# A two-layer decoder trunk: router by token in two parts, affine steps on another engine, row counts read earlier

### What is the reference?

```python
def reference(...):
    h = x
    for layer in range(2):
        y = mixer_ab(h, ...) if layer == 0 else short_conv_mixer(h, ...)
        h = layer_norm(ALPHA * h + y, ln_g[layer, 0], ln_b[layer, 0])
        y = memory_cross_attention(h, mem, ...)          # 4 heads, 256 memory tokens
        h = layer_norm(ALPHA * h + y, ln_g[layer, 1], ln_b[layer, 1])
        y = grouped_moe(h, router_w, router_b, w_gate[layer], w_up[layer], w_down[layer])
        h = layer_norm(ALPHA * h + y, ln_g[layer, 2], ln_b[layer, 2])

def grouped_moe(...):                                     # 16 experts in 4 groups, D_EXPERT 512
    scores = softmax(xt @ router_w)
    sel = scores + router_b
    group = argmax(sum of the two best sel in each group)
    idx = the two best experts of that group by sel
    wts = scores at idx, divided by their sum
    y = sum over e of gates[:, e] * (silu(xt @ w_gate[e]) * (xt @ w_up[e])) @ w_down[e]
```

### What was edited?

- `ln_h` of sublayers 0 and 2 moves from GpSimd to VectorE: for sublayer 0 to the end of the attention steps, for sublayer 2 ahead of layer 1's mixer output. That of sublayer 1 becomes `scale_residual`, four VectorE operations in the first expert pair.
- `gain_scale` stays on GpSimd and goes from ahead of the attention's `y` steps to behind the last `hT`; the load of the gains that it scales is issued after `hn_high` of tile 0.
- The router makes logits by token, tile by tile, with the tokens as the stationary side; tile 0's product stands before tile 1's `hT`. `route_t` and two small steps go; exponentials and their sum come straight from PSUM on ScalarE.
- Each engine reads the count of rounds after the first pair, not after the last.
- Scattered results come half by half of the features, and the last pair finishes one half of its down product before the other begins.
- The last normalization and the stores go by halves.

```diff
@@ -89,7 +89,10 @@
             out += [("hT", l, s, t, g) for g in range(2)]
-        return out + [("ln_h", l, s, t) for t in range(2)]
+        return out
+
+    def residual(l, s):
+        return [("ln_h", l, s, t) for t in range(2)]
 
@@ -99,7 +102,7 @@
                 ("xn", l, 2), ("xp", l, 2), ("y_first", l, 1, 0, 0), ("xn", l, 3), ("xo", l, 2), ("xp", l, 3),
-                ("y_first", l, 1, 1, 0), ("xo", l, 3)]
+                ("y_first", l, 1, 1, 0), ("xo", l, 3)] + residual(l, 0)
 
@@ -111,8 +114,9 @@
             return [("hT", l, s, t, g) for g in range(2)] + [("hn_low", l, t)] * (s == 1)
-        return ([("gain_scale", l)] * (s == 1) + [("y", l, s, 0, 0), ("y", l, s, 1, 0)] + ln(0) + [("y", l, s, 0, 1)] + hT(0)
-                + [("y", l, s, 1, 1)] + ln(1) + list(between) + hT(1) + [("ln_h", l, s, t) for t in range(2)] * (s != 1))
+        first_routed = [("route", l, 0)] * (s == 1)
+        return ([("y", l, s, 0, 0), ("y", l, s, 1, 0)] + ln(0) + [("y", l, s, 0, 1)] + hT(0) + [("y", l, s, 1, 1)] + ln(1)
+                + first_routed + list(between) + hT(1) + [("gain_scale", l)] * (s == 1))
 
@@ -147,8 +151,8 @@
 
-    a += projected_normed(0, 1, ("xk", 1, 0)) + [("route", 0), ("route_t", 0), ("route_soft", 0), ("xk", 1, 1),
-                                                 ("route_top", 0), ("weights", 0), ("place", 0)] + [("ln_h", 0, 1, t) for t in range(2)]
+    a += projected_normed(0, 1, ("xk", 1, 0)) + [("route", 0, 1), ("route_soft", 0), ("xk", 1, 1),
+                                                 ("route_top", 0), ("weights", 0), ("place", 0)]
 
@@ -156,10 +160,9 @@
     y = projected_normed(1, 0, ("xv", 1, 0, 0), ("xv", 1, 0, 1), ("xv", 1, 1, 0))
-    b += y[:1] + x_split("mem", 1) + y[1:] + [("xv", 1, 1, 1)] + x_split("xq", 1)
+    b += residual(0, 2) + y[:1] + x_split("mem", 1) + y[1:] + [("xv", 1, 1, 1)] + x_split("xq", 1)
     b += cross(1) + projected_normed(1, 1)
-    b += [(kind, 1) for kind in ("route", "route_t", "route_soft", "route_top", "weights", "place")]
-    b += [("ln_h", 1, 1, t) for t in range(2)]
+    b += [("route", 1, 1)] + [(kind, 1) for kind in ("route_soft", "route_top", "weights", "place")]
 
...
@@ -735,9 +735,11 @@
             for t in range(NT):
-                sp.wait_ge(*at(DVE, ("last", t)))
-                sp.dma_start(out[0].rearrange("(t p) d -> p t d", p=P)[:, t, :], h[:, t, :]).then_inc(stored, 16)
-            sp.wait_ge(stored, 16 * NT)
+                for half in range(2):
+                    c = slice(half * BANK, (half + 1) * BANK)
+                    sp.wait_ge(*(at(DVE, ("last", t)) if half else (half_ready, t + 1)))
+                    sp.dma_start(out[0].rearrange("(t p) d -> p t d", p=P)[:, t, c], h[:, t, c]).then_inc(stored, 16)
+            sp.wait_ge(stored, 32 * NT)
 
@@ -822,20 +824,6 @@
                     done(nc.gpsimd.tensor_scalar(gain[:], gain[:], ALPHA, None, ALU.mult))
-                elif kind == "ln_h":
-                    _, l, s, t = step
-                    pool.wait_ge(*at(DVE, ("ln_norm", l, s, t)))
-                    pool.wait_ge(gain_in, 32 * (3 * l + s + 1))
-                    if s == 1:
-
-                        pool.wait_ge(*at(DVE, ("place", l)))
-                        pool.wait_ge(*at(POOL, ("gain_scale", l)))
-                        link(nc.gpsimd.tensor_scalar(h[:, t, :], h[:, t, :], lnm[:, t, 0:1], lnm[:, t, 2:3],
-                                                     ALU.subtract, ALU.mult))
-                        link(nc.gpsimd.tensor_tensor(h[:, t, :], h[:, t, :], gain[:, 0, :], ALU.mult))
-                    else:
-                        link(nc.gpsimd.tensor_tensor(h[:, t, :], hn[:, t, :], gain[:, 0, :], ALU.mult))
-                    done(nc.gpsimd.tensor_tensor(h[:, t, :], h[:, t, :], gain[:, 1, :], ALU.add))
             assert own[0] < 4096
@@ -893,8 +881,7 @@
 
-                        for t in range(NT):
-                            act.wait_ge(*at(POOL, ("ln_h", l, 1, t)))
+                        act.wait_ge(residual_scaled, l + 1)
                     for half in range(2):
...
@@ -958,6 +945,10 @@
                         done(nc.scalar.activation(hn_high[:, t, :], hn[:, t, :], ACTF.Copy))
+                        if t == 0:
+
+                            act.wait_ge(*at(DVE, ("ln_h", l, 0, NT - 1)))
+                            gains(l, 1)
                     elif kind == "gates":
@@ -1109,20 +1100,20 @@
                         done(ins)
+                        if (l, hd) == (1, 0):
+
+                            act.wait_ge(*at(DVE, ("ln_h", 0, 2, NT - 1)))
+                            gains(1, 0)
                     elif kind == "xo":
...
                                                   ACTF.Copy))
-                        if hd == 0:
-
-                            for t in range(NT):
-                                act.wait_ge(*at(POOL, ("ln_h", l, 0, t)))
-                            gains(l, 1)
-                    elif kind == "route_soft":
-                        _, l = step
-                        act.wait_ge(*at(DVE, ("route_t", l)))
-                        done(nc.scalar.activation(sc, lg, ACTF.Exp))
-                        if l:
+                    elif kind == "route":
+                        _, l, t = step
+                        act.wait_ge(*at(DVE, step))
+                        done(nc.scalar.activation(sc[:, t, :], psum(step)[:, 0:E], ACTF.Exp, bias=top_logit[:, t:t + 1],
+                                                  accum_out=exp_sum[:, t:t + 1]))
+                        if (l, t) == (1, 1):
 
@@ -1136,10 +1127,6 @@
                                                   ACTF.Copy))
-                        if (half, m) == (1, 1):
-                            for t in range(NT):
-                                act.wait_ge(*at(POOL, ("ln_h", 0, 2, t)))
-                            gains(1, 0)
                     else:
@@ -1204,9 +1191,20 @@
 
+                def scale_residual():
+
+                    dve.wait_ge(*at(POOL, ("gain_scale", l)))
+                    for t in range(NT):
+                        ins = V.scalar_tensor_tensor(h[:, t, :], h[:, t, :], lnm[:, t, 0:1], gain[:, 0, :], ALU.subtract, ALU.mult)
+                    link(ins)
+                    for t in range(NT):
+                        ins = V.scalar_tensor_tensor(h[:, t, :], h[:, t, :], lnm[:, t, 2:3], gain[:, 1, :], ALU.mult, ALU.add)
+                    ins.then_inc(residual_scaled, 1)
+                    dve.wait_ge(residual_scaled, l + 1)
+
                 def add_out(p):
                     for i in range(4):
-                        t, half = i // 2, i % 2
+                        t, half = i % 2, i // 2
                         dve.wait_ge(scatter_done, turn(l, p, 4, i))
@@ -1231,7 +1229,9 @@
                     V.tensor_tensor(hid_in, silu, ps[:, U_BANK, :], ALU.mult).then_inc(hid_out, 1)
-                    if not first(p):
+                    if first(p):
+                        scale_residual()
+                    else:
                         add_out(p - 1)
@@ -1252,15 +1252,13 @@
                 pair(0, False, 0)
-                for t in range(NT):
-                    dve.wait_ge(*at(POOL, ("ln_h", l, 1, t)))
+                dve.wait_ge(rounds_known, l + 1)
+                nr = dve.value_load(rounds[0:1, 0:1], min_val=1, max_val=4)
                 with dve.Fori(0, BATCHES - 1) as q:
...
                 add_out(PAIRS - 1)
-                dve.wait_ge(rounds_known, l + 1)
-                nr = dve.value_load(rounds[0:1, 0:1], min_val=1, max_val=4)
                 with dve.If(nr > 1):
...
@@ -1534,11 +1532,19 @@
                         dve.wait_ge(last_in, 32)
-                        link(V.scalar_tensor_tensor(hn[:, t, :], h[:, t, :], lnm[:, t, 0:1], last_gain[:, 0, :],
-                                                    ALU.subtract, ALU.mult))
+                        for half in range(2):
+                            c = slice(half * BANK, (half + 1) * BANK)
+                            ins = V.scalar_tensor_tensor(hn[:, t, c], h[:, t, c], lnm[:, t, 0:1], last_gain[:, 0, c],
+                                                         ALU.subtract, ALU.mult)
+                        link(ins)
                         dve.wait_ge(*at(POOL, ("ln_rstd", 1, 2, t)))
-                        done(V.scalar_tensor_tensor(h[:, t, :], hn[:, t, :], lnm[:, t, 2:3], last_gain[:, 1, :],
-                                                    ALU.mult, ALU.add))
+                        for half in range(2):
+                            c = slice(half * BANK, (half + 1) * BANK)
+                            ins = V.scalar_tensor_tensor(h[:, t, c], hn[:, t, c], lnm[:, t, 2:3], last_gain[:, 1, c],
+                                                         ALU.mult, ALU.add)
+                            if half == 0:
+                                ins.then_inc(half_ready, 1)
+                        done(ins)
                     elif kind == "hn_low":
```

(74 more changed lines are left out.)

### Where does the old version spend its time?

How to read it: one execution, slowest core, us unless ns; L and a number is a source line. 1 busy time by engine, 2 the same in 40 slices (tenths; PEclk the granted TensorE clock), 3 DMA queues, 4 the chain that set the end, 5 groups by cost and what they waited for, 6 DMA issues and landing times.

```text
span 1043.1 us, 13603 instructions
## 1 busy us (share of the span) xinstructions
PE 960.8 (92%) x5428; PEld 635.6 (61%) x5428; DVE 448.5 (43%) x789; ACT 256.8 (25%) x395; POOL 131.4 (13%) x84
## 2 busy tenths in 40 slices
PE   6999899999999999999989899999995999999884
PEld 5999885499956634343434799679843443434331
DVE  2875674555324412222324675375445232323206
ACT  3544337234312101010101334123311110101000
POOL 4400410040020600000000500040100600000000
PEclk9999999999999999999999899999997999999998
DMA  9945001455356599999999946408266599999991
GB/s 305 380 148 201 27 1 52 153 178 183 133 231 241 223 383 398 426 427 427 425 428 396 333 161 215 149 7 328 110 270 254 221 370 430 423 426 424 427 416 43
DMA packets 63256, 281.00 MB, mean 269 GB/s; under 512 B 5388, under 2 KB 7620, under 8 KB 42724
## 3 DMA queue, kind: packets, MB, share of 16 engines
q1 hardware_dynamic: 60288, 273.72, 66.3%
q10 hardware_dynamic: 2820, 6.40, 1.7%
q0 software_dynamic: 96, 0.14, 0.2%
HBM read 279.20 MB, written 1.05 MB: 269 GB/s over the span
## 4 chain that ended last, share of the span: by engine, by line
PE 71%; DMA 13%; DVE 9%; ACT 3%; issue 3%; SPq 1%; POOL 0%; DVEq 0%; POOLq 0%; ACTq 0%
PE ps L1687 37%; PE ps L1781 13%; DMA ring<-in_moe_w_down 12%; PE ps L1790 10%; PE ps L1693 3%; PE ps L2101 2%; DVE ring_low L1558 2%; PE ps L1698 2%; PE ps L2088 2%; DMA ring<-in_ab_w_in 1%; ACT split L1093 1%; DVE split L1552 1%; ACT arena L891 1%; SPq L630 1%; DVE arena L1216 1%
## 5 line engine op out<-in xcount | busy, mean ns | idle before, releaser
L1687 PE MATMUL ps<-split 128*128 128x256 f32 x1312 | 239.1, 285 | 7.4 <-DVE split L1552 3.3
L1687 PEld LDWEIGHTS ps<-split 128*128 128x128 f32 x1312 | 203.7, 191 | 10.1 <-issue 5.1
L1781 PE MATMUL ps<-ring,hT 128*64 128x512 f32 x640 | 167.6, 592 | 0.0
L1687 PE MATMUL ps<-split,ring_low 128*128 128x256 f32 x496 | 140.7, 284 | 0.0
L1790 PE MATMUL ps<-ring,arena 128*64 128x512 f32 x512 | 117.5, 610 | 21.4 <-DMA ring<-in_moe_w_down 15.3
L1558 DVE TENSOR_TENSOR ring_low<-ring,split 128x2048 fp32r<-128x2048 f32 (+1 forms) x41 | 97.2, 2374 | 54.9 <-ACT split L1093 54.9
L1781 PE MATMUL ps<-arena,hT 128*64 128x512 f32 x384 | 111.2, 592 | 0.0
L1781 PEld LDWEIGHTS ps<-ring,hT 128*64 128x64 f32 x640 | 56.6, 137 | 69.7 <-issue 68.9
L1233 DVE TENSOR_TENSOR arena<-arena,ps 128x512 f32<-128x512 f32 x16 | 17.3, 1079 | 183.9 <-PE ps L1781 183.9
L1687 PEld LDWEIGHTS ps<-split,ring_low 128*128 128x128 f32 x496 | 95.0, 191 | 0.0
L1093 ACT ACTIVATE split<-ring 128x2048 fp32r<-128x2048 f32 x41 | 78.0, 1910 | 65.5 <-PE ps L1687 58.4
(11 more groups left out here) (275 smaller groups left out, 1183.6 us busy)
## 6 DMA issues: line engine op xcount, KB each, us to landing
ring<-in_moe_w_down SPq DMA_DIRECT2D x64, 1024.0 KB, 13.9
ring<-in_moe_w_up SPq DMA_DIRECT2D x24, 2048.0 KB, 15.9
ring<-in_moe_w_gate SPq DMA_DIRECT2D x32, 1024.0 KB, 12.4
arena<-in_moe_w_gate SPq DMA_DIRECT2D x32, 1024.0 KB, 16.3
ring<-in_xa_w_kv SPq DMA_DIRECT2D x8, 2048.0 KB, 9.4
arena<-in_moe_w_up SPq DMA_DIRECT2D x8, 2048.0 KB, 20.7
ring<-in_ab_w_in SPq DMA_DIRECT2D x6, 2048.0 KB, 19.9
ring<-in_sc_w_in SPq DMA_DIRECT2D x6, 2048.0 KB, 23.0
```

The lines of the kernel that those rows point to most:

```text
L1687: ins = M(dst, a, b, start=i == 0, stop=i == len(pairs) - 1)
L1781: ins = M(b[r, :], xgT[:, k, o + j * SLOTS:o + (j + 1) * SLOTS], w[j][:, k, :], start=k == 0, stop=k == KD - 1)
```

### How long did it take before?

| | |
|---|---|
| median of 3 runs | 1043.92 us (1041.52 to 1048.77) |
| the profiled execution's own time | 1044.87 us |
| its span | 1043.1 us |
| TensorE busy | 960.8 us, 92% |
| VectorE busy | 448.5 us, 43% |
| ScalarE busy | 256.8 us, 25% |
| GpSimd busy | 131.4 us, 13% |
| DMA in, mean | 269 GB/s; about 425 GB/s while the experts run |
| chain that ended last | TensorE 71%, DMA 13%, VectorE 9%, ScalarE 3% |

### Faster or slower?

Run time went down by 0.95%.

| | before | after |
|---|---|---|
| median of the runs | 1045.55 us (6 runs, 1041.52 to 1048.77) | 1034.41 us (6 runs, 1033.87 to 1036.41) |
| ratio to before | | 0.9905 (95% interval 0.9886 to 0.9925) |
| profiled execution: time, span | 1044.87, 1043.1 us | 1034.61, 1032.8 us |
| TensorE busy | 960.8 us | 956.4 us |
| VectorE busy | 448.5 us | 448.2 us |

As a change that is -11.1 us by the medians and -10.3 by the profiled spans, where the forecast had -4.4, from a median of 1043.92.

The account below looks back on a forecast made before the run. TensorE, busy 92% of the span, bounds the kernel, so only its idle waits pay. Terms -4.8 - 0.8 - 3.5 + 0.7 + 6.1 - 1.2 = -3.5, about one more for partial escape: 1039.5 us, range 1033 to 1044.

Parts of the forecast that it names:

- The affine steps on GpSimd: Norm steps moved off GpSimd, which stalls VectorE's SBUF work: TensorE waits before layer 1's queries and at layer boundaries vanish, -4.8 us.
- the scaling inside attention: Gain scaling in attention blocks a 0.35 us operation for 5.20 us, but TensorE idles only about 0.8: -0.8 us in all.
- the wait of 3.27 us: After layer 0's experts TensorE waits 3.27 us while two VectorE splits take 6.57; claimed to vanish, within the -4.8 us.
- The forecast block of the normalization: Gain scaling after the last reciprocal root blocks VectorE's normalization for 5.38 us: +5.3 in layer 1, +0.8 in layer 0; likely.
- The router: Layer 1: half the products move into TensorE's 4 us wait, gaining about 2; dropped small steps give 1.5: -3.5 us.
- the new wait for the evacuation: Layer 0's router: other products already fill the waits, and the new evacuation wait costs about 0.7 us.
- The early counts: Reading the count of rounds early saves about 0.7 us at the end.
- Storing by halves: Stores at the kernel's end, made by halves, save 0.5 us.
- the order of the last down products: Last pair's down product by halves brings nothing, as the second half still ends last.
- a block partly escaped: About one more us of gain allowed for the case that the scaling's block of the normalization is partly escaped.
- a change without the block: If scaling did not block the normalization at all, the kernel would be near 1034 us.

### Why was the prediction right in range and 5 us too high?

**The affine steps on GpSimd cost more than was forecast, and they are the main cause.** The gain and bias steps of the norms ran on GpSimd, and while GpSimd was at work on SBUF tiles VectorE's subtractions and copies in SBUF were held up. The forecast took the waits of TensorE that hung on this and left it there: 4.8 us, and 0.8 for the scaling inside attention. The three stretches in which such steps ran became 1.6, 6.1 and 2.3 us shorter, 10.0 of the 10.3 us of span: layer 0's attention, the stretch behind layer 0's experts, and layer 1's attention. With the four steps behind layer 0's experts moved alone, which also delayed the steps in layer 1's attention until VectorE had no splits to do, the kernel took 1038.4 us, 0.995 of before (0.9928 to 0.9972), and the last two stretches were as short as in the whole change. With these four alone put back it took 1041.6 instead of 1034.4, and 5.0 us of that lie in the stretch itself. Layer 0's 1.6 us are read from the traces alone: waits of TensorE of 0.9 and 0.5 us are gone there, and the forecast had only the 0.5.

**The step that failed there was the size of the wait of 3.27 us.** It was priced at its own length. Behind it TensorE ran at 0.50 of its clock, 1.2 GHz, and made 20 products in a 4 us window instead of 35. With seven spare products put into that wait, and VectorE as late as ever, the clock stayed at 1.00 and the stretch became 2.5 us shorter. The price of the wait was therefore about 6 us, not 3.3. The time of the whole kernel with the filled wait, 0.9993 of before (0.9969 to 1.0016), doesn't resolve 2.5 us; the clock and the stretch in its trace do. The Trainium skill, in "TensorE: Matmul & The Clock Gate", "What's actually happening", tells of these two clock states and of a fall when the array has idled; the granted clock of 0.50 right behind the wait agrees.

**That GpSimd blocks VectorE was right.** Two splits went from 6.57 to 2.48 us once GpSimd had nothing to do. The Trainium skill, in "SBUF — State Buffer", "Who interferes with whom", says that whichever of the two issues first holds the shared port pair for its whole instruction. The traces agree: a normalization that started 0.06 us behind a 5.37 us scaling took 6.20 us instead of 1.4.

**The forecast block of the normalization did not come: the load was timed wrongly.** The forecast had the scaling of the gain start right behind the last root, because its data would land 8 us after the issue, and charged 6.1 us for it. In layer 1 the second load was issued by 767.5 us and the scaling could start at 782.8, 15 us later; in layer 0 it was 13 us. The DMA engines were busy 1.0 of both stretches, with expert weights, against 0.80 of the stretch where the 8 us had been read. How busy they were is not the whole cause: behind layer 0's experts, at 1.05 and beside weights of the mixer, a load of this kind landed 8.8 us after its issue. Why it takes longer beside expert weights stays open. The scaling thus missed the normalization, by 1.6 us in layer 1, where that ended at 781.2; in layer 0 it came 0.6 us behind the normalization's start, and was itself held up by 0.5. With the same load issued 11 us earlier against the root, both layers lost the normalization to it (6.20 and 6.23 us) and the kernel took 1043.6 us, 9 more. The mechanism was right, and the change escapes it by the time of a load. Its price was too low as well: with the load early, router and gather took 5.5 us more in layer 1, against 5.3 forecast, but 4.4 in layer 0, against 0.8. The forecast had the products placed there hide the rest, but behind the longer wait they ran at half clock for longer, and so did the gather.

**The router was worth less than forecast.** In layer 1, 3.5 us were expected from one product moved into an idle stretch and from dropped small steps; the router and the gather behind it became 1.2 us shorter (62.5 to 61.2). The first product did go into the idle stretch. But the second took 3.56 us instead of 1.93, as TensorE was at half clock from 784 to 802 us, where the longer products of before had brought it back to 1.00 for part of the way. In layer 0 the new wait for the evacuation came (1.55 us), and its price missed the clock once more: behind it the granted clock was 0.63 and 0.51, the products placed there took 8.84 us instead of 7.14, and the stretch to the marks grew by 2.0 where 0.7 were forecast. The gather behind them escaped the half clock that it had before and took 1.6 us less, so little of this shows in the sum. With the old router put back into the new kernel it took 1035.7 us, against 1034.6 unchanged, a difference inside the noise, and by the traces 0.3 us.

**Counts and stores.** The early counts saved 0.88 and 0.3 us in the two traces, against 0.7 forecast. The kernel with late counts took 1038.3 us, 2 us more than these reads explain, and that rest is open. Storing by halves moved nothing: from the last norm to the end 8.29 us became 8.25, where 0.5 were expected. What the order of the last down products does by itself was not run.

**What the experts took back.** Both expert stages were 0.7 to 0.8 us longer in the new trace. TensorE waits there for expert weights, and the stage varies by itself: two traces of the new kernel differ by 0.4 us in layer 0 and 0.9 in layer 1, and in all traces of these kernels it took between 189.8 and 192.5 us. So this is not told apart from noise.

**The balance.** The two large errors have the same sign: 4.4 us too little for the affine steps, and 6.1 us charged for a block that stayed away. Layer 1's router, 2.3 us overrated, and the 1.5 us of the expert stages worked against them, and 1 us had been put in for a block partly escaped. That leaves about the 6 us between the forecast change of -4.4 and the -10.3 of the spans; the forecast time missed by 5 only, as the kernel before had a median 1.6 us higher in these runs. That the forecast's figure for a change without the block, near 1034 us, is the measured time is luck: the 4.4 us missing from the affine steps are about what the router and the experts took back.

### What carries over to other kernels?

When a wait of TensorE is priced, look at the granted clock behind it as well: a wait of 3.3 us cost another 2.5, and one of 1.55 us in front of well filled work another 1.7. If the wait can't be removed, spare products in it can keep the clock, as they did here at 1.00. Work on GpSimd over SBUF tiles is not off the path because GpSimd has time; place it where VectorE has nothing in SBUF to do, or give it to VectorE in such a place. And a collision that is avoided only by when a load lands should be fixed in the order of the steps, not left to the load.

### What did the runs show of the hardware?

- A product at half clock lengthens by itself: sixteen instructions of 128x128 by 128x16 took 1.93 us at 1.00 and 3.56 us at 0.50.
- The same kind of 512 KB broadcast load landed in 8.0 us with the DMA engines busy 0.80 of the time, in 8.8 at 1.05 beside mixer weights, and in 13.3 and 15.7 us at 1.0 beside expert weights. The busy share alone does not tell the time.
- GpSimd's scaling of 5.37 us over SBUF held up a normalization that reads one SBUF tile and writes with a stride (6.20 us instead of 1.37 for 1024 elements a partition), and not the reads of VectorE from PSUM: four evacuations beside it took 1.36 us, as elsewhere.
- Who started first decided which was held up: a scaling that started 0.58 us behind a normalization took 5.89 us and the normalization its usual 1.42; one that started 0.06 us ahead took its usual 5.37 and the normalization 6.20.
- Cutting out work can leave the clock low: beside the shorter router of layer 1 TensorE stayed at 0.50 until 802 us, where behind the longer one it was near 1.00 for about 7 us.
- The clock also fell behind a wait of 1.55 us between transposes and small products: to 0.63 and then 0.51 in the next windows of 2 us.
